# A one-core transformer layer: bias loads moved, four transpose banks, reordered front, filler products in the routing waits

### What is the reference?

```
proj = x @ w_in + b_in                       # q, kv, gates, u, merge gates
kc, vc = compress(k), compress(v)            # blocks of 32 tokens, stride 16: 31 rows
p_c = masked_softmax(q.kc * scale + bias_c)  # compressed branch, 8 heads
o_s, o_w = masked softmax attention with table bias (selected: all 8 blocks; window 512)
o = g0*o_cmp + g1*o_s + g2*o_w
y_a = o @ w_attn_up
z = gelu(s5_layer(u))                        # diagonal complex recurrence
y_b = (z @ w_val) * sigmoid(z @ w_gate + b)
x = layer_norm(a*x + (m0*y_a + m1*y_b) @ w_out)
group = argmax(x @ w_rg); two best experts of 8 in it; weights by softmax
y_m = sum_k w_k * (silu(x @ w_gate[e]) * (x @ w_up[e])) @ w_down[e]
out = layer_norm(a*x + y_m)
```

### Which lines change?

Five edits, in the order of the diff.

1. `bias_e` gets a place of its own in `reg_a` (columns 7168 to 8191, used by nothing else until w_out), and its sixteen DMAs move ahead of `biasT` and `toep`, right behind `s_rd`.
2. PE's order: `scores(0,0)`, `scores(0,1)`, `ssm_out(0)`, `ssm_out(1)`, `scores(0,2)`, `ssm_out(2)`, `ssm_out(3)`, `channels`, compressed transposes. ACT's order follows: four compressed exponentials, S5 copies 0 and 1, exps(0,0), exps(0,1), copy 2, exps(0,2), copy 3, Gelus. DVE's wait for `s_y` 4 moves from ahead of `minima(0,0)` to ahead of `minima(1,0)` (only pbuf's last buffer lies over `ca_re`).
3. `compressed_transposes(t)` writes ps[4 + t] and waits for `s_z` t+1 alone, not for ACT's copy of the one before.
4. `idle_products(n, bank)`, n products of the unit matrix with itself, are put into PE's list: 14 and 4 around `x1_transposes(3)`, 20 behind `logits(3)`, 3 and 11 around line 717's product, 30 ahead of the slot table's product, 22 behind it: 104 in all.
5. In front of the first 14 stands a new wait for `s_var` 4.

```diff
-        bias_e = arena[0:4 * NCMP, 16896:17920].rearrange("p (x t) -> p x t", x=2)
+        bias_e = reg_a[0:4 * NCMP, 7168:8192].rearrange("p (x t) -> p x t", x=2)
...
             sp_.wait_ge(s_rd, 32)
-            sp_.wait_ge(s_w1t, 1)
-            sp_.wait_ge(s_kmm, 4)
...
-            sp_.wait_ge(s_s, 1)
             for g in range(4):
                 for i in range(4):
...
                     sp_.dma_start(bias_e[r:r + n],
...
+
+            sp_.wait_ge(s_w1t, 1)
+            sp_.wait_ge(s_kmm, 4)
+            for i in range(P // SKEW):
+                sp_.dma_start(biasT[SKEW * i:SKEW * (i + 1)],
...
                 pe.wait_ge(s_cm, t + 1)
-                if t == 0:
-                    pe.wait_ge(s_z, 4)
-                else:
-                    pe.wait_ge(s_cte, t)
+                pe.wait_ge(s_z, t + 1)
                 for n in range(PAIRS):
-                    m = pe.transpose(ps[4][:, n * P:(n + 1) * P], pc[:, t, 2 * n:2 * n + 2, :].rearrange("p h j -> p (h j)"), eye)
+                    m = pe.transpose(ps[4 + t][:, n * P:(n + 1) * P], pc[:, t, 2 * n:2 * n + 2, :].rearrange("p h j -> p (h j)"), eye)
...
             scores(0, 0)
             scores(0, 1)
+            pe.wait_ge(s_xz, 1)
+            pe.wait_ge(s_toep, 16 * 16)
+            pe.wait_ge(s_bce, 2)
+            ssm_out(0)
+            ssm_out(1)
+            scores(0, 2)
+            pe.wait_ge(s_kcev, 8)
+            ssm_out(2)
+            ssm_out(3)
+            for n in range(4):
+                channels(n)
             for t in range(TT):
                 compressed_transposes(t)
-            scores(0, 2)
...
+            def idle_products(n, bank):
+                for _ in range(n):
+                    pe.matmul(ps[bank][:, 0:P], eye, eye, start=True, stop=True)
...
             logits(2)
+            pe.wait_ge(s_var, 4)
+            idle_products(14, 0)
             x1_transposes(3)
+            idle_products(4, 0)
             logits(3)
+            idle_products(20, 0)
...
             m.then_inc(s_rank, 1)
+            idle_products(3, 0)
             pe.wait_ge(s_nb, 1)
...
+            idle_products(11, 0)
             pe.wait_ge(s_base, 1)
...
+            idle_products(30, 0)
             pe.wait_ge(s_slot, 1)
...
             m.then_inc(s_tbl, 1)
+            idle_products(22, 2)
             turn_tokens(0)
...
+            for t in range(TT):
+                compressed_exps(t)
+            ssm_rows(0)
+            ssm_rows(1)
             exps(0, 0)
             exps(0, 1)
+            ssm_rows(2)
+            exps(0, 2)
+            ssm_rows(3)
+            for n in range(4):
+                ssm_act(n)
             for t in range(TT):
                 act.wait_ge(s_ct, t + 1)
-                act.copy(pcT[:, :, t * P:(t + 1) * P], ps[4][:, :].rearrange("p (n q) -> p n q", n=PAIRS)).then_inc(s_cte, 1)
-            exps(0, 2)
+                act.copy(pcT[:, :, t * P:(t + 1) * P], ps[4 + t][:, :].rearrange("p (n q) -> p n q", n=PAIRS)).then_inc(s_cte, 1)
...
                 dve.wait_ge(s_sc, j + 1)
-                if w >= 2 and k == 0:
+                if w == 1 and k == 0:
+                    dve.wait_ge(s_y, 4)
+                elif w >= 2 and k == 0:
                     dve.wait_ge(s_tr, 6 * (w - 1))
...
-            dve.wait_ge(s_y, 4)
             dve.wait_ge(s_bt, 16 * (P // SKEW))
```

More of the change, by code:

```diff
@@ L303, in _ @@
             sp_.wait_ge(s_rd, 32)
+            for g in range(4):
+                for i in range(4):
+                    n = min(SKEW_C, NCMP - SKEW_C * i)
+                    r = NCMP * g + SKEW_C * i
+                    sp_.dma_start(bias_e[r:r + n],
+                                  bass.AP(shift_c_dram.tensor, L - (CB - 1) - CS * SKEW_C * i + g * 2 * L,
+                                          [[HEADS * 2 * L - CS, n], [4 * 2 * L, 2], [1, L]])).then_inc(s_be, 16)
             sp_.wait_ge(s_w1t, 1)
@@ L534, in _ @@
                 m.then_inc(s_cs, 1)
[L536 to L545, removed]
             def scores(w, k):
@@ L900, in _ @@
             act.activation(vg[:, :, 2 * KV:VC], vg[:, :, 2 * KV:VC], ACT.Sigmoid).then_inc(s_gate, 1)
-            compressed_exps(0)
-            compressed_exps(1)
-            ssm_rows(0)
-            compressed_exps(2)
-            compressed_exps(3)
-            ssm_rows(1)
-            ssm_rows(2)
-            ssm_rows(3)
-            for n in range(4):
-                ssm_act(n)
             def exps(w, k):
```

### What did one profiled run look like?

The page is one execution under the profiler, slowest core; times in us unless marked ns, Lnnn a source line. Parts: engine busy times, 40 slices in busy tenths (PEclk is TensorE's granted clock), DMA queues, the critical chain, the costliest instruction groups (busy, mean ns, idle before and its releaser), DMA issues.

```text
span 1054.9 us, 14271 instructions
## 1 busy us (share of the span) xinstructions
PE 907.5 (86%) x4910; PEld 511.5 (48%) x4910; DVE 303.3 (29%) x776; ACT 173.7 (16%) x395; POOL 163.5 (16%) x264
## 2 busy tenths in 40 slices
PE   7999977989999999999538898888888988777756
PEld 3446864544444444344435555555555554344422
DVE  5970744760111111124441111111111111111116
ACT  1222136661000000100200111111111111010110
POOL 2010002440000000000001222222222222222210
PEclk9999978999999999999758999999999999999979
DMA  8341913007411221160728999999999999999463
GB/s 291 71 92 60 123 24 149 2 18 323 198 70 70 76 88 46 58 266 20 291 109 336 424 419 420 424 419 421 421 423 421 421 422 422 424 424 423 207 220 150
DMA packets 43688, 255.44 MB, mean 242 GB/s; under 512 B 15175, under 2 KB 15703, under 8 KB 26339
## 3 DMA queue, kind: packets, MB, share of 16 engines
q1 hardware_dynamic: 33124, 244.68, 58.8%
q0 software_dynamic: 10384, 9.72, 3.6%
q10 hardware_dynamic: 144, 0.55, 0.1%
HBM read 257.84 MB, written 21.04 MB: 264 GB/s over the span
## 4 chain that ended last, share of the span: by engine, by line
PE 63%; SPq 17%; DMA 6%; DVE 5%; issue 4%; ACT 4%; DVEq 0%; ACTq 0%; POOL 0%; POOLq 0%
PE ps L638 18%; PE ps L740 12%; SPq L337 10%; PE ps L760 6%; PE ps L675 5%; PE ps L413 5%; DMA reg_bo<-experts 4%; SPq L334 4%; PE ps L405 3%; SPq L314 2%; ACT arena L920 2%; PE ps L729 2%; PE ps L605 2%; DMA arena<-rows 1%; SPq L381 1%
## 5 line engine op out<-in xcount | busy, mean ns | idle before, releaser
L740 PE MATMUL ps<-arena,reg_u 128*64 128x256 f32 x1024 | 119.8, 386 | 9.4 <-DMA arena<-experts 8.0
L1461 DVE TENSOR_TENSOR small<-reg_u,ps 128x128 f32<-128x128 f32 x62 | 17.8, 287 | 353.4 <-ACT reg_u L979 353.4
L638 PE MATMUL ps<-xT,arena 128*128 128x512 f32 x256 | 111.7, 594 | 2.1 <-PE ps L638 2.1
L740 PEld LDWEIGHTS ps<-arena,reg_u 128*64 128x64 f32 x1024 | 85.6, 139 | 52.2 <-issue 30.6
L638 PEld LDWEIGHTS ps<-xT,arena 128*128 128x128 f32 x256 | 48.1, 190 | 65.6 <-issue 65.6
L760 PE MATMUL ps<-arena,small 128*64 128x512 f32 x256 | 62.0, 601 | 13.9 <-issue 12.9
L1582 POOL DMA_INDIRECT ye_scratch<-small,reg_u x31 | 30.6, 988 | 190.9 <-ACT small L986 190.9
L675 PE MATMUL ps<-reg_a,reg_bo 128*128 128x512 f32 x128 | 57.2, 607 | 2.3 <-DVE reg_bo L1304 2.3
L638 PE MATMUL ps<-reg_u,arena 128*128 128x512 f32 x128 | 57.5, 592 | 0.0
L413 PE MATMUL ps<-xT,reg_bo 128*128 128x512 f32 x128 | 55.7, 594 | 0.0
L979 ACT ACTIVATE reg_u<-ps 128x128 f32<-128x128 f32 x62 | 17.2, 278 | 230.7 <-PE ps L740 230.7
(11 more groups left out here) (261 smaller groups left out, 1195.5 us busy)
## 6 DMA issues: line engine op xcount, KB each, us to landing
arena<-experts SPq DMA_DIRECT2D x32, 2048.0 KB
arena<-experts SPq DMA_DIRECT2D x32, 1024.0 KB
reg_bo<-experts SPq DMA_DIRECT2D x8, 2048.0 KB
reg_a<-experts SPq DMA_DIRECT2D x8, 2048.0 KB
reg_a<-experts SPq DMA_DIRECT2D x15, 1024.0 KB
arena<-mid_w SPq DMA_DIRECT2D x8, 1792.0 KB, 7.4
x<-experts SPq DMA_DIRECT2D x7, 2048.0 KB
xT<-experts SPq DMA_DIRECT2D x7, 2048.0 KB
```

The source lines that it names most:

```text
L638: m = pe.matmul(ps[bank][:, :], w[:, (o + c) * P:(o + c + 1) * P], rhs[:, c, :], start=(c == 0), stop=(c == nk - 1))
L740: m = pe.matmul(ps[2 + c % 2][64 * h:64 * h + 64, 0:DE], xgT[:, x, BLK * (c % 2):BLK * (c % 2 + 1)], gates[k][:, x * 512 + h * DE:x * 512 ...
```

### What were the times without the change?

| | us |
|---|---|
| median of 3 runs | 1057.85 (1053.28 to 1058.39) |
| the profiled execution's own time | 1056.64 |
| its span (what the profile covers) | 1054.9 |

### What happened to the run time?

Run time went down by 2.4%.

| | before | changed |
|---|---|---|
| median of 4 runs, us | 1056.17 | 1029.37 |
| lowest to highest | 1053.28 to 1058.39 | 1028.52 to 1034.34 |
| span of the profiled execution | 1054.9 | 1027.1 |

The ratio is 0.9758, with a 95% interval of 0.9715 to 0.98: 2.4% faster. The forecast was 1032, the range 1026 to 1040. The spans differ by 27.8 us, where the sum gave 24.8.

A forecast was written before the change was run, and what follows sets the result against it. Bounds in turn: a front chain over SP, PE, DVE and ACT, a full PE, DVE's routing chain, then the DMA engines. Front 16.2 plus routing and stream 8.6 gave 24.8 us off 1056.64: 1031.8, forecast 1032, range 1026 to 1040.

The forecast's parts named there:

- bias_e: Front: issued earlier in SP's wait, its sixteen DMAs cost nothing, and bias_columns starts 7.1 us sooner with PE's clock kept.
- The order: Front, PE's new order: the last S5 block ends at 154.4 against 160.1, 5.7 us earlier.
- ACT behind it: Front: after the Gelus only four copies and a 1.28 us table load remain; exps(1,0) at 162.1, 15.6 us earlier.
- First values product: End of the front: at 167.6 instead of 183.82, 16.2 us earlier, with bounds of 12 and 18.
- The fillers' price: Routing: one unit-matrix product costs 0.25 us, with 0.22 and 0.47 as ends.
- The routing: Logits to first gather: warm products bring it 7.0 us earlier, as 2.1 + 2.6 + 0.5 + 1.8.
- The stream: Expert loads: load 8 issued before load 7 is done, so 1.6 us of idle DMA time go; 8.6 us with routing.
- Rival A: Routing: the clock is lost again, giving 0 to 4 us in place of 8.6; 1036.5 to 1040.4 us; 14%.
- B: Front: toep's last DMAs or DVE's compressed chain hold the new order; front gives 8 to 12; 1036 to 1040; 9%.
- C: Routing: fillers run cold throughout and outlast their waits by 20.3 us; 1060.7 us; 2%.
- D: Expert stage: the end follows PE, not the DMA stream; gain 27.0, so 1029.6 us; 3%.
- Rival E: Gathered tokens: transposes don't count as busy, so gate_up(0) runs at 1.2 GHz, stream loses 0.4 us; 1032.2; 2%.

The follow-up runs named there:

- pct_on_dve: The changed kernel with the four compressed-transpose copies moved from ACT to DVE and scores(1,0) ahead of the compressed transposes on PE; 1029.93 us.
- front_only: The changed kernel without the 104 filler products and without the wait for s_var 4; 1040.13 us.
- fillers_only: The kernel before with only the filler products and the wait for s_var 4 added; 1049.21 us.
- sixty_fillers: The changed kernel with 60 in place of 30 fillers ahead of the slot table's product; 1036.26 us.
- one_bank: The changed kernel with edit 3 undone: all compressed transposes through ps[4], behind the last Gelu; 1036.78 us.
- more_fillers: The changed kernel with 9 more fillers ahead of w_out, 25 in place of 20 behind logits(3), and 5 ahead of gate_up(0); 1028.52 us.
- no_last_fillers: The changed kernel without the last 22 fillers, between the slot table's product and the gathered tokens' transposes; 1031.09 us.
- load7_early: The changed kernel with load 7 released by the slot table and the indices, not by the first gather's landing; 1037.78 us.

### Why was the prediction right?

The forecast was 1032 and the median 1029.37. In the profiles the gain was 27.8 us where the sum had 24.8: 0.8 of the difference is the front, 0.5 the stream, and 1.7 w_out, which was luck.

- **bias_e.** The sixteen issues took 5.50 us in SP's wait from 94.67 and delayed nothing; the wait of 7.1 us went. The step is 10.2 us with the old order and 9.2 with the new one: the wait, and the clock that was lost in it.
- **The order.** Last S5 block at 154.0 (forecast 154.4), with 0.21 us of stall ahead of scores(0,2) where I had 0.5. DVE's compressed chain started at 136.1 (136.6).
- **ACT behind it.** Copies, table load, exps at 161.3 (162.1). The table load stands where I put it, but I called it an added one, and it isn't: the load at 164.16 in the earlier trace rows stood on the same path, ahead of exps(0,0), and both kernels have twelve loads in all. The sum had counted it once, so no time hangs on this.
- **First values product** 17.0 us earlier against 16.2. From the moment PE is free for `bias_columns`, edit 1 gives 10.2 and edits 2 and 3 together 6.3; the other 0.5 is launch and what precedes every edit (line 448's transposes alone start 0.35 earlier, 94.44 before and 94.10 changed).
- **The fillers' price.** 0.23 us where I took 0.25, with 0.22 and 0.47 as ends; every wait was long enough. The routing gave 7.0, as summed, and its four parts came out near too: 2.6, 2.5, 0.4 and 1.6 where I had 2.1, 2.6, 0.5 and 1.8.
- **The stream.** 1.6 us forecast, 2.15 measured: a term that was too small. That the end gives back part of PE's gain was right (10.6 us at gate_up(0)'s end become 9.2). But I had all of PE's time beyond load 7's landing as slack, and it isn't: in pct_on_dve gate_up(0) took 5.16 us, and load 8 was issued 7.92 us behind load 7, within the 9.4 us that I gave that load, and yet g and s together were 1.3 us longer (449.0 against 447.8). The DMA engines moved 24.1 MB in the 60 us from load 7's issue there, and 24.6 in the changed kernel.
- **Not in the sum.** 1.7 us at w_out. I said that nothing was changed from 245 to 508 us, which is true of the instructions; but PE's 2.32 us wait there cost a cold stretch in the kernel before. Of the seven profiles with all three front edits three were spared it and four not; of the five that lack one of them, none was spared. front_only shows that the front edits don't ensure it; whether they make it likelier is open.
- **Rival A** was not the case in the changed kernel's profile, but happened in the counts of fillers_only, sixty_fillers, one_bank, more_fillers and, in part, no_last_fillers and pct_on_dve, for 0.6 to 2.2 us. I gave it 14%, and priced it as the loss of at least 4.6 us, which was too much: the clock came back within the fillers.
- **Rivals B, C, D.** toep was never awaited. DVE's chain cost 1.32 us ahead of scores(0,1), which my times had in them (scores(0,1) ends at 141.2, forecast 141.4), and 0.21 ahead of scores(0,2). C needs cold fillers throughout; cold ones cost 0.45, just above the 0.426 from which it decides, but only the 3 and the 11 behind the counts ever were. D would have had s unchanged; it grew by 1.4, so 2.15 of the 3.6 us in g reached the end.
- **Rival E**, after the Trainium skill, "TensorE: Matmul & The Clock Gate", Part 4, on transposes: in the changed kernel the clock is 1.00 through 529 to 531.5, where PE does only transposes, and through gate_up(0). Seven profiles have just the 22 fillers there and a gather on time; in six of them gate_up(0) took 3.67 us. In pct_on_dve, with the same transposes, it took 5.16:

```profile
532.00:534.00 2.00, 1.09 (x8) 0.86 (x8) 0.84 (x2) 0.00 (x0) 0.18 (x1) 1.00 0.59 123
...
534.50:535.00 0.50, 0.40 (x2) 0.33 (x4) 0.00 (x0) 0.00 (x0) 0.50 (x1) 0.50 0.92 393
```

So the trace of the changed kernel doesn't agree with what the rule would make of it, and one of seven profiles does; the rule itself is not settled here. The fall in pct_on_dve cost 1.5 us in g and 1.3 at the last gate_up; for a wholly cold gate_up(0) I had put 0.4.

What stays open: why the same wait costs the clock in one execution and not in another, and where the slower single runs lose it.

### What carries over to other kernels?

Look first for a small transfer queued behind others whose only reason to be late is a shared place in memory: 1024 free columns of a tensor were worth 10 us here. Products that fill waits paid here while each run was shorter than its wait, and what they lengthened when it wasn't went to the end undiminished. Count their gain up to where the next engine's queue takes over, here the issue of the first load that reuses a slot, and only part of it beyond. Don't issue a bulk load ahead of a small gather on which the loads behind it depend: here that cost 8.4 us.

### What did the runs show of the hardware?

- The first indirect gather took 3.5 us from its issue when alone, and 8.0 beside a load of 3 MB whose two parts were issued 2.4 and 1.2 us ahead of it (load7_early); it landed with the load.
- PE's clock fell while PE was busy without a pause to speak of: in more_fillers behind 3.1 us of products of 64 columns and of one column, with 0.19 us of idle time in the 9 us before. Idle time isn't the only thing before a fall.
- Behind the same wait of 2.32 us ahead of w_out the stretch up to logits(2) took 64.17 us in nine of twelve profiles, with part of it at the lower clock, and 62.47 in three. In one_bank's profile the clock fell to 0.50 in an exchange between PE and ACT with waits of 2.26 and 0.77 us, in the middle of dense work.
- A run's time and its mean granted clock went together: in the changed kernel 0.992 at 1028.5 and 1028.8 us, 0.987 at 1029.9 and 1034.3.
